# Reordering low parts, transposes and roots around the memory keys of a hybrid encoder block

## The edit

- Low parts: the gate-and-up piece that GpSimd subtracted is subtracted by VectorE like all others; VectorE subtracts that piece, the first gate-and-up piece and the second `o` piece in two halves, with steps of the hidden input between the halves.
- Memory keys: of each head, TensorE runs the first half of the keys' piece ahead of the transposes and the second half behind them. VectorE makes the second piece's low part ahead of the first combination, ScalarE splits the second piece ahead of the first exponentials and copies a head's transposed probabilities (`turned`) behind the next head's exponentials.
- SSD root: ScalarE takes it after the last exponentials, VectorE scales by it ahead of `mv` 1's low part, and TensorE runs half of the memory values' second piece between the two groups of transposes.
- Cross-attention: the first half of the probabilities is transposed ahead of the last memory values and copied ahead of the second half's scaling.

```diff
--- before.py
+++ after.py
@@ -72,7 +72,6 @@
 RAW = ["A0", "G0", "G1", "C0", "Z2"] * 2 + ["E0", "E1", "F0", "F1", "A0", "G0", "G1", "C0", "Z2"]
 RAW += [LATER[n % 12] for n in range(PIECES - len(RAW))]
 
-BY_POOL = [PIECE_OF["gu", 1]]
 HIGH = ["D0", "D1", "C1"] * 6
 HIGH += [("Z0", "D0", "D1", "C1")[n % 4] for n in range(PIECES - len(HIGH))]
 
@@ -270,7 +269,7 @@
         s_own = sem("s_own")
         s_raw = {k: sem(f"s_raw{k}") for k in LATER}
 
-        weights_high, weights_low, pool_low, weights_used = (sem(n) for n in ("weights_high", "weights_low", "pool_low", "weights_used"))
+        weights_high, weights_low, weights_used = (sem(n) for n in ("weights_high", "weights_low", "weights_used"))
 
         gu_hi, gu_lo, gu_used, wd_summed, wd_out = (sem(n) for n in ("gu_hi", "gu_lo", "gu_used", "wd_summed", "wd_out"))
         unit_done, unit_free, tg_done, silu_done, ta_done = (sem(n) for n in ("unit_done", "unit_free", "tg_done", "silu_done", "ta_done"))
@@ -818,16 +817,19 @@
                     nc.scalar.activation(vm[:, m, j * HALF:(j + 1) * HALF], PS[:, 4 + 3 * m], ACT.Copy, scale=r_tok[:, 2, m:m + 1]).then_inc(mkv_out, 1)
 
             split("mk", 0)
+            split("mk", 1)
             exps(0)
-            split("mk", 1)
             following = [("mk", 3), ("mv", 0), ("mv", 1), ("out", 0)]
             for h in range(AH):
                 keys_out(h)
-                turned(h)
+                if h == 0:
+                    split("mk", 2)
                 if h < AH - 1:
                     exps(h + 1)
-                if h == 0:
-                    split("mk", 2)
+                turned(h)
+                if h == AH - 2:
+                    act.wait_ge(ninv_done, 1)
+                    nc.scalar.activation(y_stat[:, 3], y_stat[:, 2], ACT.Sqrt).then_inc(nroot_done, 1)
                 split(*following[h])
                 if h == 0:
 
@@ -841,8 +843,6 @@
                 last = nc.scalar.activation(sq_own[:, HALF + h * P:HALF + (h + 1) * P], PS[:, 5, h * P:(h + 1) * P], ACT.Square,
                                             accum_out=o_stat[:, 0, h:h + 1])
             last.then_inc(nsq_done, 1)
-            act.wait_ge(ninv_done, 1)
-            nc.scalar.activation(y_stat[:, 3], y_stat[:, 2], ACT.Sqrt).then_inc(nroot_done, 1)
             act.wait_ge(ninv_done, 2)
             nc.scalar.activation(o_stat[:, 3], o_stat[:, 2], ACT.Sqrt).then_inc(nroot_done, 1)
             split("out", 1)
@@ -1019,13 +1019,6 @@
                 keys = kmT[:, 2 * n:2 * n + 2]
                 nc.gpsimd.tensor_tensor(keys, keys, r_mem[:, 1].unsqueeze(1).to_broadcast([P, 2, M]), ALU.mult).then_inc(keys_rooted, 1)
 
-            for i in BY_POOL:
-                pool.wait_ge(weights_high, i + 1)
-                for n in range(4):
-                    part = slice(n * HALF, (n + 1) * HALF)
-                    last = nc.gpsimd.tensor_tensor(low[RAW[i]][:, part], raw[RAW[i]][:, part], high[HIGH[i]][:, part].bitcast(F32), ALU.subtract)
-                last.then_inc(pool_low, 1)
-
         @block.tensor
         def _(pe):
             mm = nc.tensor.matmul
@@ -1340,10 +1333,7 @@
             def piece(kind, n):
 
                 i = PIECE_OF[kind, n]
-                if i in BY_POOL:
-                    pe.wait_ge(pool_low, BY_POOL.index(i) + 1)
-                else:
-                    pe.wait_ge(weights_low, i + 1 - sum(n < i for n in BY_POOL))
+                pe.wait_ge(weights_low, i + 1)
                 return high[HIGH[i]], low[RAW[i]]
 
             def products(o, left, right, first, last):
@@ -1380,13 +1370,14 @@
 
             scores(0)
             memory_keys(0, 0)
+            memory_keys(0, 1)
             for h in range(AH):
-                memory_keys(h, 1)
                 if h < AH - 1:
                     scores(h + 1)
+                    memory_keys(h + 1, 0)
                 turn(h)
                 if h < AH - 1:
-                    memory_keys(h + 1, 0)
+                    memory_keys(h + 1, 1)
                 else:
                     memory_values(0, 0)
                 values(h)
@@ -1397,12 +1388,12 @@
             for k in range(4):
                 last = nc.tensor.transpose(PS[:, 0, k * P:(k + 1) * P], y_n[:].rearrange("p h d -> p (h d)")[:, k * P:(k + 1) * P], ident)
             last.then_inc(mix_tr, 1)
+            memory_values(1, 0)
             pe.wait_ge(mix_normed, 2)
             for k in range(4):
                 last = nc.tensor.transpose(PS[:, 1, k * P:(k + 1) * P], o_n[:, k], ident)
             last.then_inc(mix_tr, 1)
-            for m in range(2):
-                memory_values(1, m)
+            memory_values(1, 1)
 
 
             def streamed(kind, n, o, xT_, ready):
@@ -1456,10 +1447,11 @@
             turned(0, qx, 1, mq_tr)
             memory_values(3, 0)
             memory_scores(1)
+            pe.wait_ge(mp_done, 1)
+            turned(0, pm, 0, mp_tr)
             memory_values(3, 1)
-            for n in range(2):
-                pe.wait_ge(mp_done, n + 1)
-                turned(0, pm, n, mp_tr)
+            pe.wait_ge(mp_done, 2)
+            turned(0, pm, 1, mp_tr)
             memory_outputs(0)
             memory_outputs(1)
             for n in range(4):
@@ -2032,11 +2024,13 @@
                     own.done(ts(r_mem[:, 0], PS[:, 1, 0:M], 1.0 / D, EPS, ALU.mult, ALU.add))
                     nc.vector.reciprocal(r_tok[:, 1], r_tok[:, 0])
                     nc.vector.reciprocal(r_mem[:, 0], r_mem[:, 0]).then_inc(rs_inv, 1)
-            def low_part(kind, n):
+            def low_part(kind, n, a=0, b=PIECE):
 
                 i = PIECE_OF[kind, n]
                 dve.wait_ge(weights_high, i + 1)
-                tt(low[RAW[i]][:], raw[RAW[i]][:], high[HIGH[i]][:].bitcast(F32), ALU.subtract).then_inc(weights_low, 1)
+                last = tt(low[RAW[i]][:, a:b], raw[RAW[i]][:, a:b], high[HIGH[i]][:, a:b].bitcast(F32), ALU.subtract)
+                if b == PIECE:
+                    last.then_inc(weights_low, 1)
 
 
             def largest(h):
@@ -2068,8 +2062,8 @@
             add_share(TC - 1)
             dve.wait_ge(yd_done, 1)
             tt(y_n[:], y_n[:], PS[:, 7].rearrange("p (h d) -> p h d", h=NH), ALU.add).then_inc(y_read, 1)
+            low_part("mk", 1)
             combine(0)
-            low_part("mk", 1)
             largest(1)
             dve.wait_ge(y_read, 1)
             own.done(tt(y_n[:], y_n[:], y_o[:], ALU.add))
@@ -2083,12 +2077,12 @@
                 if h == 1:
                     dve.wait_ge(nsq_done, 1)
                     mean_root(y_stat[:, 0], y_stat[:, 1], y_stat[:, 2], M, ninv_done)
+            dve.wait_ge(nroot_done, 1)
+            tt(y_n[:].rearrange("p (g r) d -> p g (r d)", g=2), y_n[:].rearrange("p (g r) d -> p g (r d)", g=2),
+               y_stat[:, 3].unsqueeze(2).to_broadcast([P, 2, M]), ALU.mult).then_inc(mix_normed, 1)
             low_part("mv", 1)
             dve.wait_ge(nsq_done, 2)
             mean_root(o_stat[:, 0], o_stat[:, 1], o_stat[:, 2], P, ninv_done)
-            dve.wait_ge(nroot_done, 1)
-            tt(y_n[:].rearrange("p (g r) d -> p g (r d)", g=2), y_n[:].rearrange("p (g r) d -> p g (r d)", g=2),
-               y_stat[:, 3].unsqueeze(2).to_broadcast([P, 2, M]), ALU.mult).then_inc(mix_normed, 1)
             dve.wait_ge(nroot_done, 2)
             tt(o_n[:], PS[:, 5].rearrange("p (h e) -> p h e", h=AH), o_stat[:, 3].unsqueeze(2).to_broadcast([P, AH, P]), ALU.mult).then_inc(mix_normed, 1)
             low_part("out", 0)
@@ -2170,6 +2164,10 @@
                 p = two_tiles_of(pm[:, part(n)])
                 tt(p, p, m_sum[:, 1, h].unsqueeze(2).to_broadcast([P, 2, M]), ALU.mult).then_inc(mp_done, 1)
 
+            def probs_turned(n):
+                dve.wait_ge(mp_tr, n + 1)
+                nc.vector.tensor_copy(pT[:, part(n)], bank_tiles(n)).then_inc(mpT_done, 1)
+
             queries_turned(0)
             low_part("mv", 3)
             memory_largest(0)
@@ -2177,25 +2175,27 @@
             low_part("o", 0)
             memory_probs(0)
             memory_largest(1)
+            probs_turned(0)
             memory_probs(1)
+            probs_turned(1)
             for n in range(2):
-                dve.wait_ge(mp_tr, n + 1)
-                nc.vector.tensor_copy(pT[:, part(n)], bank_tiles(n)).then_inc(mpT_done, 1)
-            low_part("o", 1)
-            for n in range(2):
+                low_part("o", 1, n * D, (n + 1) * D)
                 dve.wait_ge(in_hi, n + 5)
                 tt(oT_l[:, part(n)], bank_tiles(2 + n), oT_h[:, part(n)].bitcast(F32), ALU.subtract).then_inc(in_lo, 1)
             low_part("o", 2)
             low_part("o", 3)
             used(dve, "o", 1)
             residual(0, flat(x2), 5, x3)
-            low_part("gu", 0)
+            low_part("gu", 0, 0, D)
             gained(2, G_FFN2)
+            low_part("gu", 0, D, PIECE)
             h_low(2)
             low_part("gu", 2)
             used(dve, "o", 3)
```

(2 more changed lines are left out.)

## The computation

```python
def reference(x, mem, ...):                       # x (1, 1024, 1024), mem (1, 256, 1024), f32
    h = rms_norm(x, ffn1_norm_g)
    x = x + 0.5 * swiglu(h, w_gate1, w_up1, w_down1)          # D_FF 2816
    h = rms_norm(x, mix_norm_g)
    proj = h @ w_in
    y_ssd = ssd_mixer(proj[..., :IN_SSD], ...)    # ends in rms_norm over 2 groups of 256
    y_diff = diff_attention(proj[..., IN_SSD:], ...)          # 4 heads, two softmaxes each
    x = x + concatenate([y_ssd, y_diff]) @ w_out
    h = rms_norm(x, xattn_norm_g)
    m = rms_norm(mem, mem_norm_g)
    x = x + memory_cross_attention(h, m, w_q, w_kv, w_o)
    h = rms_norm(x, ffn2_norm_g)
    x = x + 0.5 * swiglu(h, w_gate2, w_up2, w_down2)
    return rms_norm(x, final_norm_g)

# diff_attention, one block of 128 queries
        sc = jnp.einsum("bqhtd,bkhtd->bhtqk", q_blk, k)
        pr = jax.nn.softmax(sc, axis=-1)
        a = pr[:, :, 0] - lam * pr[:, :, 1]
        return jnp.einsum("bhqk,bkhe->bqhe", a, v)

def memory_cross_attention(h, mem_h, w_q, w_kv, w_o):
    q = (h @ w_q).reshape(b, s, 4, 256)
    kv = (mem_h @ w_kv).reshape(b, m, 2, 4, 256)
    k, v = kv[:, :, 0], kv[:, :, 1]
    pr = jax.nn.softmax(einsum("bqhd,bkhd->bhqk", q, k) * 256 ** -0.5, axis=-1)
    o = jnp.einsum("bhqk,bkhd->bqhd", pr, v)
    return o.reshape(b, s, D_MODEL) @ w_o
```

## Baseline

| what | before |
|---|---|
| time, median of 3 (lowest to highest) | 1088.98 us (1067.09 to 1224.79) |
| the profiled execution's own time | 1068.82 us |
| its span, slowest core (fastest core) | 1067.0 us (1061.9) |
| granted TensorE clock, mean of each core | 0.997 to 1.000 |
| TensorE busy | 1051.3 us, 99% |
| VectorE busy | 784.6 us, 74% |
| ScalarE busy | 473.2 us, 44% |
| GpSimd busy | 59.6 us, 6% |
| TensorE idle, 840 to 995 us | 3.9 of 155 us |
| VectorE busy, 975 to 1055 us | 71.4 of 80 us |
| second piece of the memory keys (raw_G), issued | 850.8 us |
| issue to landing, median of the two raw_G pieces there | 8.2 us |

### Its profile

One profiled execution on the slowest core, in us unless ns is written; L12 is line 12 of the kernel. 1 busy time (PEld: TensorE's weight loads), 2 busy tenths in 40 slices (PEclk: granted clock), 3 DMA queues, 4 the chain that ended last, 5 costly groups with the idle time before them and its releaser, 6 DMA issues.

```text
span 1067.0 us, 13025 instructions; the slowest of 8 cores (1061.9 to 1067.0 us)
## 1 busy us (share of the span) xinstructions
PE 1051.3 (99%) x5076; PEld 872.3 (82%) x5076; DVE 784.6 (74%) x1013; ACT 473.2 (44%) x624; POOL 59.6 (6%) x46
## 2 busy tenths in 40 slices
PE   7999999999999999999999999999999999999997
PEld 5888888888888888888888888787879978887886
DVE  5897788787788878665665772587864586878986
ACT  6643333333333333434543552114213466668775
POOL 0000000000000000000200222200100411002000
PEclk9999999999999999999999999999999999999999
DMA  8204465485375434587566652242211162999991
GB/s 255 82 0 170 166 205 181 147 249 174 131 248 189 141 123 148 188 264 235 191 197 197 192 163 101 79 139 99 69 50 41 46 232 80 329 339 340 346 349 69
DMA packets 60605, 185.22 MB, mean 174 GB/s; under 512 B 5248, under 2 KB 5504, under 8 KB 50432
## 3 DMA queue, kind: packets, MB, share of 16 engines
q1 hardware_dynamic: 60400, 184.13, 52.1%
q10 hardware_dynamic: 144, 0.26, 0.1%
HBM read 151.60 MB, written 32.24 MB: 172 GB/s over the span
## 4 chain that ended last, share of the span: by engine, by line
PE 89%; issue 6%; DVE 2%; DMA 1%; POOL 1%; ACT 0%; SPq 0%; POOLq 0%
PE PS L1119 12%; PE PS L1118 12%; PE PS L1120 12%; PE PS L1094 7%; PE PS L1092 7%; PE PS L1093 7%; PE PS L1159 3%; PE PS L1161 3%; PE PS L1160 3%; PE PS L1351 3%; PE PS L1353 3%; PE PS L1352 3%; PE PS L1255 1%; PE PS L1253 1%; PE PS L1254 1%
## 5 line engine op out<-in xcount | busy, mean ns | idle before, releaser
L1636 DVE TENSOR_TENSOR sl<-sr,sh 128x1024 fp32r<-128x1024 f32 x77 | 94.7, 1233 | 57.1 <-ACT sh L613 56.9
L613 ACT ACTIVATE sh<-sr 128x1024 fp32r<-128x1024 f32 x77 | 81.1, 1060 | 101.6 <-DMA sr<-hid_ops 101.6
L1118 PE MATMUL PS<-th_t,op_h 128*128 128x512 f32 x320 | 124.5, 389 | 0.0
L1119 PE MATMUL PS<-tl_t,op_h 128*128 128x512 f32 x320 | 124.5, 389 | 0.0
L1092 PE MATMUL PS<-sh 128*128 128x512 f32 x308 | 119.8, 389 | 0.0
L1093 PE MATMUL PS<-sl,sh 128*128 128x512 f32 x308 | 119.8, 389 | 0.0
L1094 PE MATMUL PS<-sh,sl 128*128 128x512 f32 x308 | 119.8, 389 | 0.0
L1118 PE MATMUL PS<-XH,op_h 128*128 128x512 f32 x240 | 93.4, 389 | 0.0
L1119 PE MATMUL PS<-XL,op_h 128*128 128x512 f32 x240 | 93.4, 389 | 0.0
L644 ACT ACTIVATE u<-PS 128x512 f32<-128x512 f32 x57 | 34.1, 599 | 124.9 <-PE PS L1120 124.9
L1641 DVE TENSOR_TENSOR wgu_rest<-wgu_raw,op_h 128x512 fp32r<-128x512 f32 x80 | 55.0, 688 | 42.3 <-ACT op_h L631 42.3
(11 more groups left out here) (479 smaller groups left out, 2417.8 us busy)
## 6 DMA issues: line engine op xcount, KB each, us to landing
wgu_raw<-in_wgu SPq DMA_DIRECT2D x21, 1024.0 KB, 6.4
sr<-hid_ops SPq DMA_DIRECT2D x77, 256.0 KB, 4.1
hid_ops<-hs SPq DMA_DIRECT2D x10, 1792.0 KB, 10.0
raw_G<-in_w_tail SPq DMA_DIRECT2D x12, 1024.0 KB, 15.3
sr<-wd_sums SPq DMA_DIRECT2D x44, 256.0 KB, 2.8
raw_A<-in_w_tail SPq DMA_DIRECT2D x9, 1024.0 KB, 14.9
sr<-in_wd SPq DMA_DIRECT2D x33, 256.0 KB, 3.2
raw_E<-in_w_tail SPq DMA_DIRECT2D x8, 1024.0 KB, 15.4
```

Of the source, the lines that this page charges most:

```text
L613: nc.scalar.activation(step_high[n % 7][:], step_raw[n % 7][:], ACT.Copy).then_inc(gu_hi, 1)
L1118: mm(o, h[:, k], x_ops_h[j][:, k], start=k == 0 and j in (0, 1, 3), stop=False, skip_group_check=on)
L1119: mm(o, h[:, k], x_ops_l[j][:, k], start=False, stop=False, skip_group_check=on)
L1636: tt(step_rest[n % 7][:], step_raw[n % 7][:], step_high[n % 7][:].bitcast(F32), ALU.subtract).then_inc(gu_lo, 1)
```

## A guess before measuring

TensorE, busy 99% of the span at full clock, was taken to bound the kernel. Waits removed, 2.6 + 0.8 = 3.4 us off 1068.8, less about 0.5 for new waits, gave about 1065.5 us, range 1062 to 1070.

## Timing with the edit

Slower: a run takes 1.6% more time than it did.

The changed kernel took 1085.3 us (median of 6, 1084.47 to 1175.2), the kernel before 1078.58 us (median of 6, 1067.09 to 1224.79). The ratio is 1.0156, with a 95% interval of 1.0131 to 1.018: slower by 1.6%, which is still within 2%, where 1065.5 us (1062 to 1070) was forecast. The ratio compares the fastest executions of each kernel, and one thing is needed to understand it: the executions of the kernel before that enter it (1067.09, 1067.98 and 1068.17 us) had no core with a reduced clock as far as their times tell, while all six of the changed kernel had at least one pair of cores with one.

A forecast was written before the change was run, and what follows sets the result against it.

The forecast's parts named there:

- full clock as the base of the sum: Whole kernel: TensorE busy 99% of the span at full clock, so only its idle time counts, off 1068.8 us.
- The waits of 1.5, 0.8 and 0.3 us: TensorE's waits for the memory keys' second low part, the SSD root and the probabilities' first half: all vanish, 2.6 us.
- The 1.3 us wait for GpSimd's low part: Before the feed-forward: VectorE takes 2.28 us more, its chain ends about 0.4 us after TensorE is ready; 0.8 us back.
- small new waits for the heads' transposes: Memory attention: each head's values stand behind the next head's exponentials, costing about 0.5 us.
- VectorE's slack: Later feed-forward stretch: VectorE is near 90% busy, and its slack absorbs 2.3 us more.
- The sum: 2.6 + 0.8 = 3.4 us off 1068.8, less about 0.5 for small new waits: about 1065.5 us.
- The rival: Memory keys' second piece lands at 859, first exponentials slip 3.5 us, second scores wait 2 to 3: about 1071; no separate chance.

## Review

### Why the prediction was wrong

The forecast was a small gain, 1065.5 us, from taking away TensorE's waits. The measured comparison came out 1.6% slower. In what follows a pair is two neighbouring cores (0 and 1, 2 and 3, 4 and 5, 6 and 7), and it has fallen where both have a mean granted clock under 0.99.

**The main cause of the measured outcome is a reduced TensorE clock in the first seventh of the kernel, on at least one pair of cores, and not the change.** In the changed kernel's profile cores 0 and 1 were granted 0.81 of the full clock from about 13 to 172 us. Between 12 and 172 us core 0 got through 612 matmuls instead of 700, and the two cores ended at 1082.7 and 1079.4 us, while the other six ended at 1058.6 to 1064.0. The edit acts from about 850 us on. Run again, the same program took 1063.15 us in an execution where all cores kept the full clock, against 1066.93 us for the kernel before in such an execution on that chip; and the kernel before had a fallen pair in 10 of its 11 executions there and took 1088.85 us in the median, against 1084.34 for the changed one. Pairs fell in 21 of 44 cases before and 11 of 24 after. The 1.6% compares executions of the kernel before that had no such pair, as far as their times tell, with executions of the changed kernel that all had one. That the result stayed within 2%, as forecast, is luck: it has another reason than the forecast gave.

Point by point:

- **The failed step: full clock as the base of the sum.** The prediction reasoned that TensorE is busy 99% at full clock, so that only idle time can be given back, and took 1068.8 us, the time of one profiled execution at full clock, as its base. It put a loss of clock at nothing without a reason. The runs showed about 22 us for it: cores of fallen pairs ended at 1081.35 us in the median and cores at full clock at 1059.65, in the same kernel. The measured times of the kernel before, 1067.09 to 1224.79 us with a median of 1088.98, already showed that most of its executions weren't like the profiled one. The range of 1062 to 1070 held only executions without a fallen pair. For the stretch that the change touches the reasoning was right.
- **The waits of 1.5, 0.8 and 0.3 us vanish, 2.6 us.** Right. None of them is left on any core of the changed kernel. With the memory keys' reordering alone the 1.5 us wait went, the other two stayed, and a wait of 0.2 us for a head's copied transposes came.
- **The 1.3 us wait for GpSimd's low part goes only partly, 0.8 us comes back.** Too small: all of it went. The estimate had added VectorE's new work to its chain. But the two halves of 1.22 us went into gaps of 0.81 and 0.70 us in which VectorE had waited for TensorE's transposes and ScalarE's high part, and with GpSimd idle the last low part took 0.68 us instead of 1.41. From the residual to the end of that part it was 4.3 us before and is 4.1 now, with 2.4 us more work in it. With GpSimd's part alone given back to the changed kernel the 1.3 us wait returned, and cores at full clock ended at 1061.35 instead of 1059.65 us.
- **About 0.5 us of small new waits for the heads' transposes.** The mechanism was right and its size smaller: one wait of 0.2 us, on four of the eight cores.
- **VectorE's slack later absorbs 2.3 us more.** Right: TensorE has no wait behind 1000 us.
- **The sum.** Its terms, 3.4 us off 1068.8 and 0.5 back, give 1065.9 and not the 1065.5 that was forecast; the slip of 0.4 us decides nothing. The traces show 3.9 us of waits gone and 0.2 new on some cores, so 3.7 or 3.9. Executions without a fallen pair took 3.8 us less on the same chip, one of each kernel. Cores at full clock ended 4.35 us earlier there (1064.0 to 1059.65, medians), but the changed kernel's first measurement had 1060.65, so such a median is good to about 1 us.
- **The base itself held a smaller loss of clock.** In the profiled execution of the kernel before, core 0, the slowest, waited 2.42 us for inputs until 17.98 us, and then TensorE ran at a reduced clock for some 3 us: 128x512 products started 0.43 us apart instead of 0.23, which is about half speed. Between 18 and 24 us it got through 20 matmuls and core 1 through 29 (core 0, then core 1):

```profile
18.00:24.00 6.00, 6.00 (x20) 4.79 (x21) 6.00 (x6) 6.00 (x8) 0.00 (x0) 0.72 1.02 367
```

```profile
18.00:24.00 6.00, 6.00 (x29) 4.95 (x28) 6.00 (x7) 5.85 (x7) 0.00 (x0) 1.00 0.92 322
```

  Nine matmuls at 0.23 us are about 2 us, an estimate, and as much as lies between this execution, 1068.82 us, and the fastest ones without a fallen pair (1066.76 to 1067.13). That this makes the difference is not shown, as those have no trace. Cores 4 and 5 of the changed kernel's first profile show the same 0.72 behind waits of 2.1 and 2.2 us; they are the last two of its six cores at full clock.
- **The rival: the second piece lands late, so the first exponentials slip and TensorE waits, 1071 us.** Its first half happened: ScalarE waited 3.67 us for the piece on core 0, the table load followed, and the first exponential began 2.2 us after its row maximum was ready. (In the execution at full clock the wait was 2.76 us and the slip 2.0.) Its second half didn't: the exponentials were through at 882.8 us, when TensorE had just finished the first keys' products, and VectorE, which combines them later than before, had the second piece's low part to make first. TensorE shows no wait there. It isn't the cause of the slower result.

Of the low clock itself the runs show how often it comes, and not what triggers it. Its frequency differed between chips: the kernel before had a fallen pair in 10 of 11 executions on one and 3 of 15 on the other. The Trainium skill, "TensorE: Matmul & The Clock Gate", section "Seeing it yourself", describes a peak-current limit that takes a die's clock to 13/16 once a third core of the die runs dense matmuls and holds it while the load lasts. The level agrees with this case (0.81 measured). The extent and the duration don't, in most executions: the clock fell pair by pair, often while the other pair of the die stayed at 1.00, and it rose again after about 160 us with TensorE as busy as before, so here the measurement decides. One execution looked like the page's: with GpSimd's part given back to the changed kernel, the four cores of one die once had a mean clock of 0.811 to 0.812 and ended at 1222.5 to 1225.3 us. That it is a limit of current is the page's word; no run here shows it.

### What to carry to other kernels

Before a difference of a few us is put down to an edit, look at the span and the granted clock of every core: the metric is the slowest core, and here one pair at 0.81 for 160 us cost five times what the edit gave. Compare cores or executions with the same clock, take how often each kind occurs from many runs of both kernels on the same chip, and take the base of a forecast from the spread of the times, not from the one execution that was profiled. Where most executions lose clock, say in the forecast which kind of execution it is for. When an engine gets extra work, look where its gaps are: work cut into pieces that fit between its waits can cost nothing, as VectorE's 2.4 us did here.

### What the runs showed of the hardware

- **A low clock in pairs.** In four profiled executions pairs of cores (two neighbouring cores of a die) fell to 0.81 between 12 and 16 us and rose back between 171 and 177 us, about 160 us later, both cores of a pair within a microsecond of each other. A 128x512 matmul took 433 ns in the records instead of 389, and in a row of them one started every 0.26 us instead of every 0.23. Cores of such a pair ended about 22 us late (1086.05 against 1064.0 in the kernel before; 21.4 to 22.1 us in it and in the four kernels run beside it). That is less than the 30 us that a loss of 0.19 over 160 us would be if the time went by the clock alone (an estimate), as a matmul took 14% more time (612 instead of 700 in 160 us) and not 23%.
- **GpSimd slows VectorE, and moving an operation moves the victim.** The low part that took 3.35 us beside GpSimd's scaling of the keys takes 2.29 us now, but the multiplication behind it, 0.81 us before, takes 1.57 us, since it is the one beside that scaling now. The multiplication and GpSimd's scaling, before:

```profile
861.99 0.81 DVE L2054 TENSOR_SCALAR pr<-pr,a_inv,lam 128x1024 f32<-128x1024 f32 x1
863.78 1.46 POOL L1020 TENSOR_TENSOR kmT<-kmT,r_mem 128x512 f32<-128x512 f32 x1 [17.77 <-ACT kmT L813]
```

  and GpSimd's scaling in the changed kernel, where the multiplication starts at 884.06:

```profile
883.65 1.42 POOL L1020 TENSOR_TENSOR kmT<-kmT,r_mem 128x512 f32<-128x512 f32 x1 [17.77 <-ACT kmT L812]
```

  The Trainium skill, "SBUF — State Buffer", section "Who interferes with whom", says that the two engines share a pair of ports, and that a VectorE instruction with two inputs in SBUF contends with a GpSimd instruction that reads SBUF. The trace agrees for the subtraction, which has two such inputs (3.35 us beside the scaling, 2.29 without it). The multiplication has one tensor as input, and for it only its two times are shown.
- **The products of zeros at the start bought nothing.** The kernels run five 128x512 products of zeros on TensorE while the first inputs land. Without them the first real products took 0.63 us each in the records on core 1, until about 13.8 us:

```profile
8.15 0.77 PE L1049 MATMUL PS<-XH,wgu_h 128*128 128x512 f32 x1 [8.15 <-DVE XL L1514]
8.71 0.63 PE L1050 MATMUL PS<-XL,wgu_h 128*128 128x512 f32 x1
9.14 0.63 PE L1051 MATMUL PS<-XH,wgu_l 128*128 128x512 f32 x1
```

  They start 0.43 us apart instead of 0.23. Yet cores at full clock ended at 1060.15 us (median of 36), within what the changed kernel's two measurements gave (1060.65 and 1059.65). With the products TensorE still waits 0.2 to 3.8 us for its first inputs, core by core, in the first profile of the changed kernel, so the time that they save can be lost again; that this is the whole reason is not shown. With ten such products instead of five the cores ended at 1061.4. The granted clock reads 1.00 in that stretch although the spacing of the products says half speed, so for the first microseconds the durations are the better witness.
